# One v row in eight scaled on ScalarE and added by GpSimd, one more in eight from TensorE to VectorE

## What was changed

Outside the last two items, slot 3 of every eight is scaled by its weight in its ring slot by ScalarE and then added to XB by GpSimd, in GpSimd's queue just ahead of the gather that reuses that slot. VectorE leaves slot 3 and takes slot 5 from TensorE, so it adds 5, 6 and 7 (6 and 7 in the last sixteen slots of a pair of items, where slot 5 stays on TensorE and slot 6 leaves it). The last two items are as before.

```diff
 def on_dve(s):
     n, k = divmod(s, SLOTS)
-    if n >= ITEMS - 2 or k >= SLOTS - 16 and n == last(GROUP_OF[n]):
+    if n >= ITEMS - 2:
         return k % 4 == 3
-    return k % 8 in (3, 6, 7)
+    if k >= SLOTS - 16 and n == last(GROUP_OF[n]):
+        return k % 8 in (3, 6, 7)
+    return k % 8 in (3, 5, 6, 7)
+
+
+def on_pool(s):
+    return s < SLOTS * (ITEMS - 2) and s % 8 == 3
...
+            def add_row(s):
+                n, k = divmod(s, SLOTS)
+                pool.wait_ge(s_scaled, s // 8 + 1)
+                if dve_rank(s):
+                    pool.wait_ge(s_vdve, dve_rank(s))
+                xo = XB[:, n % 4, :]
+                pool.tensor_tensor(xo, ring[:, s % RING, D:2 * D], xo, ALU.add).then_inc(s_vdve, 1)
+
             for s in range(TOTAL):
                 n, k = divmod(s, SLOTS)
                 if k == 0:
                     pool.wait_ge(s_idx, n + 1)
                 if s >= RING:
                     old = s - RING
+                    if on_pool(old):
+                        add_row(old)
                     if on_dve(old):
                         pool.wait_ge(s_vdve, dve_rank(old) + 1)
...
                 for s in range(4 * q, 4 * q + 4):
-                    if not on_dve(s):
+                    if not on_dve(s) or on_pool(s):
                         continue
...
+                        if on_pool(4 * q + 3):
+                            v = ring[:, (4 * q + 3) % RING, D:2 * D]
+                            act.wait_ge(s_land[(4 * q + 3) % RING], 16 * ((4 * q + 3) // RING + 1))
+                            act.activation(v, v, ACT.Copy, scale=wgt[:, c0 + 3:c0 + 4]).then_inc(s_scaled, 1)
...
                     if s % 4 == 1:
                         add_row(4 * q)
-                        add_row(4 * q + 1)
+                        if not on_dve(4 * q + 1):
+                            add_row(4 * q + 1)
```

More of the change, by code:

```diff
@@ L233, in build @@
         s_stored = [sem(f"s_stored{k}") for k in range(4)]
+        s_scaled = sem("s_scaled")
         s_dve, s_act = sem("s_dve"), sem("s_act")
```

## The program it belongs to

```python
def peer_ffn(h, w_q, sub_keys, u, v):
    ...
    gate = jax.nn.softmax(best, axis=-1)
    ...
    def block(args):
        hx, ex, gx = args
        ue = u[ex]
        act = jax.nn.gelu(jnp.einsum('btd,bthkd->bthk', hx, ue).astype(jnp.float32), approximate=False)
        ve = v[ex]
        return jnp.einsum('bthk,bthkd->btd', (gx * act).astype(ve.dtype), ve)
```

## The kernel as it stood

| | before |
|---|---|
| median of 3 runs | 3682.87 us (3672.66 to 3688.22) |
| the profiled execution | 3681.2 us, its span 3679.4 us |
| PE busy | 2934.3 us (80%) |
| DVE (VectorE) busy | 2655.0 us (72%) |
| POOL (GpSimd) busy | 1222.0 us (33%) |
| ACT (ScalarE) busy | 1018.9 us (28%) |
| gathers' DMA queue | 1073.81 MB, 73.1% of 16 engines' span |
| all DMA | 346 GB/s over the span |
| granted TensorE clock, mean | 0.893 |

### One profiled run, no edit

The page is one execution under the profiler, slowest core; times in us unless marked ns, Lnnn a source line. Parts: engine busy times, 40 slices in busy tenths (PEclk is TensorE's granted clock), DMA queues, the critical chain, the costliest instruction groups (busy, mean ns, idle before and its releaser), DMA issues.

```text
span 3679.4 us, 32233 instructions
## 1 busy us (share of the span) xinstructions
PE 2934.3 (80%) x10440; PEld 1865.8 (51%) x10440; DVE 2655.0 (72%) x5533; ACT 1018.9 (28%) x1985; POOL 1222.0 (33%) x1039
## 2 busy tenths in 40 slices
PE   8858889597886979779786988969788697976766
PEld 7646546374554646456353654636455464642222
DVE  2247776887788767887768877787778876788665
ACT  1112242233322334123322224222332233322111
POOL 0012343233432334333432334333343333434443
PEclk9778989798998989889898998979899898997888
DMA  3219999798998989899997999989899898998997
GB/s 140 114 53 389 367 391 392 304 401 347 404 354 333 388 317 385 331 364 374 396 410 300 388 376 386 370 317 378 343 394 364 330 376 307 387 363 339 421 421 328
DMA packets 181317, 1273.40 MB, mean 346 GB/s; under 512 B 21152, under 2 KB 21408, under 8 KB 30624
## 3 DMA queue, kind: packets, MB, share of 16 engines
q0 software_dynamic: 147456, 1073.81, 73.1%
q1 hardware_dynamic: 31392, 189.16, 12.7%
q10 hardware_dynamic: 2304, 8.39, 0.6%
HBM read 1262.89 MB, written 8.39 MB: 346 GB/s over the span
## 4 chain that ended last, share of the span: by engine, by line
PE 51%; DVE 23%; DMA 11%; issue 8%; ACT 6%; POOL 0%; DVEq 0%; ACTq 0%; POOLq 0%
PE acc L1196 20%; DMA ring<-in_peer,idx 10%; PE pD L972 7%; DVE ring L691 7%; PE pA L1138 6%; PE pA L1161 5%; PE pD L979 2%; PE pC L972 2%; DVE XB L666 2%; DVE ar L558 1%; ACT L711 1%; DVE ar L639 1%; PE pC L979 1%; PE pA L1041 1%; DVE ar L615 1%
## 5 line engine op out<-in xcount | busy, mean ns | idle before, releaser
L394 POOL DMA_INDIRECT ring<-in_peer,idx x1024 | 1219.6, 1191 | 2423.9 <-PE acc L1196 1916.2
L1196 PE MATMUL acc<-ring,diag 128*128 128x512 f32 x2680 | 1395.9, 671 | 409.9 <-ACT diag L932 365.7
L691 DVE CUSTOM_DVE_ANT_0 ring<-ring,H 128x1024 f32<-128x1024 f32 x1024 | 1230.1, 1224 | 270.6 <-DMA ring<-in_peer,idx 261.3
L1196 PEld LDWEIGHTS acc<-ring,diag 128*128 128x128 f32 x2680 | 560.7, 216 | 1091.8 <-issue 606.9
L666 DVE SCALAR_TENSOR_TENSOR XB<-ring,wgt,XB 128x1024 f32<-128x1024 f32 x354 | 454.9, 1285 | 19.7 <-DVE wgt L656 0.3
L921 ACT ACTIVATE gel<-dots 128x4 f32<-128x4 f32 x256 | 52.5, 205 | 1310.2 <-DVE dots L691 1309.0
L711 ACT ACT_TABLE_LOAD x291 | 373.4, 1283 | 12.2 <-DVE XB L673 3.7
L972 PE MATMUL pD<-hTx,wst 128*128 128x256 f32 x1344 | 335.2, 407 | 29.5 <-ACT kT L747 19.1
L972 PEld LDWEIGHTS pD<-hTx,wst 128*128 128x128 f32 x1344 | 272.6, 205 | 101.8 <-issue 28.4
L932 ACT ACTIVATE diag<-ident,wgt 128x128 f32<-128x128 f32 x670 | 222.8, 392 | 313.8 <-DVE wgt L656 313.5
L1161 PE MATMUL pA<-hTx,wst 128*128 128x256 f32 x896 | 200.3, 379 | 0.0
(11 more groups left out here) (186 smaller groups left out, 2739.0 us busy)
## 6 DMA issues: line engine op xcount, KB each, us to landing
wst<-in_w_all SPq DMA_DIRECT2D x133, 1024.0 KB, 9.5
ring<-in_w_all SPq DMA_DIRECT2D x19, 1024.0 KB, 15.7
ring<-in_peer,idx POOLq DMA_INDIRECT x1024, 10.9
H<-in_norm SPq DMA_DIRECT2D x16, 512.0 KB, 9.2
ar<-in_x SPq DMA_DIRECT2D x8, 512.0 KB, 4.0
XB<-in_x SPq DMA_DIRECT2D x8, 512.0 KB, 8.1
stream<-XB ACTq DMA_DIRECT2D x8, 512.0 KB, 6.8
ar<-stream SPq DMA_DIRECT2D x8, 512.0 KB, 3.7
```

The lines of the kernel that those rows point to most:

```text
L394: pool.indirect_dma_start(ring[:, s % RING, :], None, peer[:, :], bass.IndirectOffsetOnAxis(idx[:, n % 4, k:k + 1], 0)).then_inc(s_land[s ...
L691: dve.tensor_tensor_reduce(u, u, H[:, n % 3, :], 1.0, 0.0, ALU.mult, ALU.add, dots[:, k:k + 1]).then_inc(s_dot, 1)
L1196: mm = pe.matmul(acc[:, j * 512:(j + 1) * 512], diag[:, r % RD, :], ring[:, s % RING, D + j * 512:D + (j + 1) * 512], start=(k == 0), stop ...
```

## Timing with the edit

Slower: a run takes 6.4% more time than it did.

| | before | after |
|---|---|---|
| median | 3682.32 us (3672.66 to 3688.22, 4 runs) | 3918.12 us (3917.22 to 3920.69, 4 runs) |
| the profiled execution's span | 3679.4 us | 3915.4 us |
| granted TensorE clock, mean | 0.893 | 0.839 |

The change made the kernel slower: the ratio is 1.0644, 95% interval 1.0621 to 1.0668, or 236 us. (The median of before is 3682.32 us with one more run than in the table further up.)

A forecast was written before the change was run, and what follows sets the result against it. The prediction held that no engine bounds the kernel throughout (PE 51% of the chain, VectorE 23%, the gathers' DMA 11%). It summed 3683 - 65 (rows off PE) + 30 (VectorE's stalls) = 3648 us, range 3580 to 3720.

The forecast's parts named there:

- The wait of VectorE: Before rows 5, 6, 7 VectorE stalls 0.5 to 1.8 us for GpSimd's add: 112 adds, 134 us, about 30 us counted.
- The price of one add: GpSimd's add of row 3, estimated at one to two of VectorE's 1.285 us adds: 1.3 to 2.6 us.
- That the add costs only its wait: For GpSimd's add the sum charged only VectorE's stall, about 30 us.
- The gain from PE: 112 of 670 rows leave PE: at most 123 us by the chain, about half taken, 65 us.
- The gathers' rate: Gathers already move 346 GB/s on average, given as a reason to take about half of PE's gain.
- GpSimd's room and the late gathers: GpSimd idles 2423.9 us before gathers, so capacity suffices; the next gather goes out later by the add's length, with slack.
- ScalarE's scale: Scaling slot 3 on ScalarE has room, at 28% busy; no cost in the sum.

## Looking back

### Why the prediction was wrong

It said 3648 us, from 65 us gained on PE and 30 us lost by VectorE's wait; measured was 3918 us, a loss of 236 us. The main cause is VectorE's wait for GpSimd's add, 126 of the 236 us. With the same add writing into its own ring slot, so that VectorE did not have to wait for it, the kernel took 3792 us instead of 3918 (126 us less); with the add three gathers earlier in GpSimd's queue and nothing left out, again 3792 us. The rest, by runs that differ in one thing each (the three in the middle leave rows 3 out of the output):

| step | time | difference |
|---|---|---|
| before | 3682 us | |
| slot 3 taken off VectorE, only scaled by ScalarE | 3646 us | -36 |
| slot 5 moved from PE to VectorE | 3720 us | +74 |
| GpSimd's add, nobody waits for it | 3792 us | +73 |
| VectorE waits for GpSimd's add: the change | 3918 us | +126 |

The sizes belong to this order of steps. GpSimd's add costs 199 us in all (3918 against 3720); but VectorE's dots, adds and weight products are lengthened beside it by 58 us in the kernel with the wait and by 104 us in the one without, so the 126 us are what the wait costs net of that difference. The move of slot 5 cost about the same, 70 us, with slot 3 still on VectorE and nothing scaled (3752 against 3682 us).

Point by point:

- **The wait of VectorE: the mechanism right, the size wrong.** The prediction saw that the add of row 3 stands behind a gather and that VectorE waits for it before rows 5, 6 and 7. It read a stall of 0.5 to 1.8 us from one stretch, took 1.2 us for each of 112 adds, 134 us, and let VectorE's chain share of 23% of it count: 30 us. The trace after has 252 us of idle time ended by that add, in 53 waits of 4.8 us on average and up to 8.9 us, and the runs put its cost at 126 us, half of the idle time. The stretch it was read from was one in which VectorE had just been waiting for data as well (1.96 us before the dot ahead of its adds). Where VectorE is ahead, it stands until PE has freed row 2, the gather that reuses that slot is out, and GpSimd has added for 2.36 us: 5.62 us up to 1931.64 us of the trace after. And a share of the chain before tells what VectorE's work weighs there; it was no measure for a new wait that in turn holds up the engine that feeds PE. The wait for data, in the timeline of the kernel before:

```profile
1820.66 1.23 DVE L691 CUSTOM_DVE_ANT_0 ring<-ring,H 128x1024 f32<-128x1024 f32 x1 [1.96 <-DMA ring<-in_peer,idx]
```

- **The price of one add: within its bounds.** 2.38 us on average, against an estimate of 1.3 to 2.6 us.
- **That the add costs only its wait: wrong, and absent from the sum.** VectorE's dots and weight products that fell on an add of GpSimd stood still: a product of 0.157 us took 2.31 us, until the add ended. With a memset of 1.82 us in the add's place the kernel took 3720.5 us, just as with nothing there (3719.6 us); with the add it took 3792.5 us, and VectorE was busy for 108 us more. The Trainium skill has this in "SBUF — State Buffer", section "Who interferes with whom": a VectorE instruction with two SBUF inputs contends with a GpSimd instruction that reads SBUF, and not with one that only writes it. The runs here agree, with 73 us for an add that reads and 1 us for a memset that only writes. The prediction's sum had no term of this kind.
- **The gain from PE: wrong in sign, the step that failed besides the wait.** The prediction priced the 112 rows that leave PE by PE's share of the chain and took half of it, 65 us gained. Measured with the same number of adds on VectorE as before (slot 5 for slot 3) and no add on GpSimd, the kernel was 37 us slower than before (3720 against 3682 us). With slot 1 in the place of slot 5, as many rows off PE and as many adds on VectorE, it was 82 us faster than before (3600 us). The rows are equally long, so it is the place that decides. With 5, 6 and 7 VectorE runs three adds (4.06 us) in one block before it comes to the dots that everybody waits for, and 53 of the 59 us that slot 5 added to the first fourteen items of the traces lie in the stretches with that block. That the block is the mechanism is argued from this and not shown by itself: moving slot 1 instead also splits PE's rows two and two instead of three and one, and most of its advantage, 71 of 108 us, lies in the stretches without the block. The prediction had counted VectorE's adds, found three before and three after, and taken that as no change.
- **The gathers' rate: misread.** The prediction halved the gain because "gathers already move 346 GB/s". That is all DMA; the gathers alone moved 1073.81 MB in 3679.4 us, 292 GB/s. The halving is not what failed, since the whole term had the wrong sign.
- **The lower clock: seen, its own cost not shown.** The mean granted clock fell from 0.893 to 0.839, and a matmul of the v rows took 707 instead of 671 ns. When most of the missing rows were replaced by products on PE that nobody uses, the clock rose from 0.868 to 0.881, but the kernel got 24 us slower (3720 to 3744 us). And the kernel with slot 1 in place of slot 5 was the fastest of all, 3600 us, with 692 ns for such a matmul against 697 ns with slot 5. So the clock is not what separates the two places; a part in the rest of the loss is not excluded.
- **GpSimd's room and the late gathers: right.** The in-order queue with 1.82 us of work added 112 times, and nothing read, cost 1 us. ScalarE's scale took 1.13 us each; the step with it in was 36 us faster than before, so it did not undo what VectorE gained there, while its own cost was not measured.

### What to carry to other kernels

When work goes to an engine whose queue also issues the gathers, look at what stands ahead of it in that queue and who waits behind it: a wait between two engines that were coupled only through a buffer ring closes a loop, and it is priced by a run without the wait, not by the old chain's shares. Before GpSimd is given an elementwise operation, look at what VectorE runs beside it: here two SBUF inputs on VectorE's side and a read on GpSimd's excluded each other. And when rows are moved to an in-order engine, ask behind which of its operations they will stand, and what order is left on the engine that gives them up: the same number of adds as one and two, instead of one block of three, went with 119 us of difference.

### What the runs showed of the hardware

GpSimd's add of 128x1024 float32 took 2.36 us (median), against 1.22 us for VectorE's `tensor_tensor` of that shape. Where it met a dot of VectorE, one of the two was held up. Four dots that began 0.53 to 0.54 us before an add took 3.98 to 3.99 us instead of 1.22 and ended 1.09 us after the add. Fourteen dots that began 0.70 to 0.92 us before an add kept their 1.22 us, and the adds took 2.51 to 2.72 us. VectorE's operations with one SBUF input ran on: 22 MAX8 operations of 128x256 beside adds took 0.41 us each on average, as elsewhere. Between 1145.46 and 1147.82 us in the trace after, while GpSimd added, replacements and index searches of 0.28 us kept their usual length too, and only the dot behind them took 2.15 us. The timeline of the kernel after, GpSimd's add, the last replacement and that dot:

```profile
1145.46 2.36 POOL L398 TENSOR_TENSOR XB<-ring,XB 128x1024 f32<-128x1024 f32 x1
...
1146.45 0.28 DVE L657 MATCH_REPLACE8 ar<-t,ar 128x128 f32<-128x128 f32 x1
...
1146.76 2.15 DVE L709 CUSTOM_DVE_ANT_0 ring<-ring,H 128x1024 f32<-128x1024 f32 x1
```

A granted clock that is 6% lower went with a matmul line 5% longer in the mean. Bringing a part of the clock back with 364 matmuls that nobody uses brought no time back.
